# One core: the expert rows of a mixture-of-experts layer summed by TensorE in the last stage

## The chip, the core and the metric

The kernel runs on one core of a Trainium2 chip. The metric is the device time of one execution in microseconds (us). The core's engines are named as in the profile: PE (TensorE, matrix products; PEld is its weight load), DVE (VectorE), ACT (ScalarE), POOL (GpSimd) and SP (SyncE, which here only issues transfers). Each engine works through its own queue in order; engines wait for each other through semaphores.

## What is computed

One decoder layer for 512 prompt rows and 32 sample rows of width 1024 (`D`). Only the end matters here: every row was sent to 8 of 64 experts (`TOP_K = 8`), each expert's answer comes back as one row of 1024, a shared expert adds a ninth, and the sum is gated, added to the residual and normalised:

```python
outs = lax.map(expert_block, ...)                                   # gated expert answers
routed = jnp.zeros_like(h).at[tok].add(outs.reshape(m_rows, d))     # sum of 8 rows for each token
shared = (jax.nn.silu(h @ w_sh_gate) * (h @ w_sh_up)) @ w_sh_down
ff = routed + shared
x = x + g2 * ff
y = rms_norm(x, g_final)
```

All of it is fp32.

## The kernel before, in words

There are four stages, each a block of its own: one program for each engine, and at the block's end all five engines meet before any goes on. Stage 3 (the block of line 1251) ends with the expert loop: PE multiplies gathered rows by the expert weights, which SP streams into `stream`; ACT and DVE scale the two halves of the answer (L1452, L1667) and POOL scatters it with an indirect transfer to `expert_rows` in HBM (L1352, semaphores `scat`). After the loop POOL waits for all scatters and gathers (L1355 to L1358); the other engines fall out of their loops and wait at the block's end.

Stage 4 (`stage_4`, block of line 1830) is the last part. It takes the rows in five tiles, in `order = [NPT, 0, 1, 2, 3]`: first the 32 sample rows, then four tiles of 128 prompt rows. `j` counts the tiles in that order, `t` is the tile. For each tile:

- SP loads the 8 expert rows of every token from HBM into a ring of three places in `stream`, as two transfers of four rows each (L1838, semaphores `first_in` and `second_in`). Place `j % 3` is loaded again for tile `j` once tile `j - 3` is wholly finished (`y_ok`).
- PE adds the shared row `ysh` and expert rows 0 to 3 in PSUM, by products with the identity matrix, in two halves of 512 columns (L1878 and L1880): ten products for a tile. The profile has each fp32 product as two passes.
- POOL adds row 7 to row 6 in place (`last_two`, L1849). DVE adds rows 4 and 5 (L1899), then that sum and POOL's (L1903), then PE's sum out of PSUM (L1905).
- DVE multiplies by the gate (L1909), adds the residual (L1910), forms the mean of squares (L1911, L1912); POOL takes the inverse root (L1857); DVE scales by it and by `g_final` (L1915). Most DVE steps wait for the step before (`step`).
- ACT's queue issues the store of the tile (L1865).

The ring covers the floats of `stream` in which stage 3 keeps its expert weights. `work` holds three tiles of 1024 columns; two of them are the outputs `y`.

Of the kernel before, what the change touches and what calls it, by code (L numbers as in the profile page):

```python
# [20 lines left out]
ALU = mybir.AluOpType  # L21
ACT = mybir.ActivationFunctionType
AX = mybir.AxisListType

P = 128
D = 1024
# [4 lines left out]
NPT = SEQ // P  # L31
NT = NPT + 1
# [7 lines left out]
NE, TOPK, NGRP, GSZ = 64, 8, 8, 8  # L40
# [26 lines left out]
def rows(t):  # L67
    return P if t < NPT else NS
# [67 lines left out]
def layer(nc, io):  # L136
    ctx = ExitStack()

    def sem(name):
        return ctx.enter_context(nc.semaphore(name))  # L140
# [4 lines left out]
    psum = ctx.enter_context(nc.psum_tensor("psum", [P, 8, 512], F32))  # L145
# [4 lines left out]
    expert_rows = nc.dram_tensor("expert_rows", (NTOK * TOPK, D), F32, kind="Internal").ap()  # L150
# [3 lines left out]
    stream = keep("stream", [P, 96 * 256])  # L154
# [906 lines left out]
    def stage_3():  # L1061
# [66 lines left out]
        gu_in = [sem(f"s3_gu_in{i}") for i in range(2)]  # L1128
        dn_in = [sem(f"s3_dn_in{i}") for i in range(2)]
        gath = [sem(f"s3_gath{i}") for i in range(2)]  # L1130
        scat = [sem(f"s3_scat{i}") for i in range(2)]
        ROUNDS = -(-TRIPS // 3)
        v_step = sem("s3_v_step")
# [2 lines left out]
        room = h2T[:, :, :].rearrange("p k n -> p (k n)")  # L1136
        gate2 = room[:, 0:2 * D].rearrange("p (a n) -> p a n", a=2)
        gfin = room[:, 2 * D:3 * D]

        def trips(eng):  # L1140

# [109 lines left out]
        with nc.Block() as block:  # L1251
            @block.sync
            def _(sp):
# [32 lines left out]
                def down_weights(i, c):  # L1286

                    b, here = 6 * i + c, dn_in[c % 2]
                    for j in range(LANES):
                        e, new = expert_of(sp, b, j), is_new(b, j)  # L1290
                        with sp.If(new > 0):
                            sp.wait_ge(s["dn"], 2 * b - 2 + DN0)
                            load_down(sp, wslot[c % 2][j], weights_of("w_exp_down", e), here)
                        with sp.If(new < 1):
                            sp.wait_ge(s["dn"], 2 * b - 2 + DN0)
                            sp.sem_inc(here, 16)
# [3 lines left out]
                with sp.Fori(0, ROUNDS) as i:  # L1300
                    for h in range(3):
                        with sp.If(nb > 3 * i + h):
                            gate_up_weights(i, 2 * h + 1)
                            sp.wait_ge(s["go"], 3)
                            down_weights(i, 2 * h)
                            with sp.If(nb > 3 * i + h + 1):
                                gate_up_weights(i, 2 * h + 2)
                            down_weights(i, 2 * h + 1)

            @block.gpsimd  # L1310
            def _(pool):
# [358 lines left out]
            def _(pe):  # L1670
# [142 lines left out]
                    pe.transpose(psum[:, n, 0:P], ident, ident).then_inc(s["xt_ps"], 1)  # L1813
                pe.wait_ge(dn_in[1], 32 * nb)
                down_lanes(pe, 1, lambda n: pe.wait_ge(s[("out_lo", "out_hi")[n]], blocks - 1 + NT))
        stage_4(x2, ysh, gate2, gfin, room[:, 3 * D:3 * D + 3 * NT].rearrange("p (a t) -> p a t", a=3), work)
        st.close()

    def stage_4(x2, ysh, gate2, gfin, ss, work):
        ring = stream[:, 0:3 * TOPK * D].rearrange("p (s k n) -> p s k n", s=3, k=TOPK)  # L1820
        H = TOPK // 2
        order = [NPT, *range(NPT)]
        two_ok, sums, sum_read, y_ok, ms, rs = (sem(f"s4_{n}") for n in ("two_ok", "sums", "sum_read", "y_ok", "ms", "rs"))
        first_in = [sem(f"s4_first{i}") for i in range(3)]
        second_in = [sem(f"s4_second{i}") for i in range(3)]
        y_out = [sem(f"s4_y_out{i}") for i in range(2)]
        v_step = sem("s4_v_step")
        rows_of = expert_rows.rearrange("(n k) d -> n k d", k=TOPK)

        with nc.Block() as block:  # L1830
            @block.sync
            def _(sp):
                for j, t in enumerate(order):
                    r = rows(t)
                    if j >= 3:
                        sp.wait_ge(y_ok, j - 2)
                    for a, signal in ((0, first_in), (H, second_in)):
                        sp.dma_start(ring[0:r, j % 3, a:a + H, :],  # L1838
                                     rows_of[t * P:t * P + r, a:a + H, :]).then_inc(signal[j % 3], 16)
                sp.wait_ge(stored, 16 * n_stores[0])  # L1840

            @block.gpsimd
            def _(pool):
                def last_two(j):

                    r = rows(order[j])
                    pool.wait_ge(second_in[j % 3], 16 * (j // 3 + 1))
                    a, b = ring[0:r, j % 3, TOPK - 2, :], ring[0:r, j % 3, TOPK - 1, :]
                    pool.tensor_tensor(a, a, b, ALU.add).then_inc(two_ok, 1)  # L1849

                last_two(0)
                for j, t in enumerate(order):
                    r = rows(t)
                    if j + 1 < NT:
                        last_two(j + 1)
                    pool.wait_ge(ms, j + 1)
                    pool.tensor_tensor(ss[0:r, 2, t:t + 1], ss[0:r, 1, t:t + 1], cst[0:r, C_POW:C_POW + 1], ALU.pow).then_inc(rs, 1)  # L1857

            @block.scalar
            def _(act):  # L1860
                for j, t in enumerate(order):
                    act.wait_ge(y_ok, j + 1)
                    dst = (io["y_prompt"][0, t * P:(t + 1) * P, :] if t < NPT else
                           io["y_sample"].rearrange("b t n -> (b t) n"))
                    act.dma_start(dst, work[0:rows(t), j % 2, :]).then_inc(y_out[j % 2], 16)  # L1865
                act.wait_ge(y_out[0], 3 * 16)
                act.wait_ge(y_out[1], 2 * 16)

            @block.tensor
            def _(pe):  # L1870
                for j, t in enumerate(order):
                    r = rows(t)
                    pe.wait_ge(first_in[j % 3], 16 * (j // 3 + 1))
                    if j >= 2:
                        pe.wait_ge(sum_read, j - 1)
                    for n in range(2):
                        cols = slice(n * 512, (n + 1) * 512)
                        pe.matmul(psum[0:r, 2 * (j % 2) + n, :], ident[0:r, 0:r], ysh[0:r, t, cols], start=True, stop=False)  # L1878
                        for k in range(H):
                            last = pe.matmul(psum[0:r, 2 * (j % 2) + n, :], ident[0:r, 0:r], ring[0:r, j % 3, k, cols],  # L1880
                                             start=False, stop=(k == H - 1))
                    last.then_inc(sums, 1)

            @block.vector
            def _(v):
                n_step = [0]

                def step(ins):
                    n_step[0] += 1
                    ins.then_inc(v_step, 1)  # L1890
                    v.wait_ge(v_step, n_step[0])

                for j, t in enumerate(order):
                    r, b = rows(t), 2 * (j % 2)
                    y = work[0:r, j % 2, :]
                    v.wait_ge(second_in[j % 3], 16 * (j // 3 + 1))
                    if j >= 2:
                        v.wait_ge(y_out[j % 2], 16 * (j // 2))
                    step(v.tensor_tensor(y, ring[0:r, j % 3, H, :], ring[0:r, j % 3, H + 1, :], ALU.add))  # L1899
                    for k in range(H + 2, TOPK - 1):  # L1900
                        if k == TOPK - 2:
                            v.wait_ge(two_ok, j + 1)
                        step(v.tensor_tensor(y, y, ring[0:r, j % 3, k, :], ALU.add))  # L1903
                    v.wait_ge(sums, j + 1)
                    step(v.tensor_tensor(y, psum[0:r, b:b + 2, :].rearrange("p a n -> p (a n)"), y, ALU.add))  # L1905
                    v.sem_inc(sum_read, 1)  # L1906
                    if j == 0:
                        v.wait_ge(last_in, 48)
                    step(v.tensor_tensor(y, y, gate2[0:r, t // NPT, :], ALU.mult))  # L1909
                    step(v.tensor_tensor(x2[0:r, t, :], x2[0:r, t, :], y, ALU.add))  # L1910
                    step(v.tensor_tensor_reduce(y, x2[0:r, t, :], x2[0:r, t, :], 1.0, 0.0, ALU.mult, ALU.add, ss[0:r, 0, t:t + 1]))  # L1911
                    step(v.tensor_scalar(ss[0:r, 1, t:t + 1], ss[0:r, 0, t:t + 1], 1.0 / D, EPS, ALU.mult, ALU.add))  # L1912
                    v.sem_inc(ms, 1)  # L1913
                    v.wait_ge(rs, j + 1)
                    v.scalar_tensor_tensor(y, x2[0:r, t, :], ss[0:r, 2, t:t + 1], gfin[0:r], ALU.mult, ALU.mult).then_inc(y_ok, 1)  # L1915

    kv = ExitStack()
    keeps = {n: kv.enter_context(nc.sbuf_tensor("sb_" + n, [P, NT, W], F32)) for n in "kv"}
# [34 lines left out]
```

## Time and profile before

| | us |
|---|---|
| median of three runs | 1372.69 (1372.29 to 1375.23) |
| the profiled execution, its own time | 1369.98 |
| its span, first to last instruction | 1368.1 |
| start of the last block's work | 1291.36 |
| last block, to the end of the span | 76.8 |

The span is what the views of the trace measure; 1.88 us of the profiled execution's time lie outside it. In the views a time is a start in us from the start of the span, followed by the duration; "idle before" is how long the engine had nothing to run ahead of the instruction, and "<-" names what ended that. PEclk is the clock granted to TensorE as a share of 2.4 GHz: 0.50 is 1.2 GHz. A duration of a matmul in the trace reaches past the start of the next one, since matmuls are pipelined, so that the pace of PE is the distance between starts.

### The profile page before, as it was taken

The page shows a single profiled execution, that of the slowest core. Times are in us where ns is not written, and L with a number is a line of the kernel's source. Part 1 is how long each engine was busy: PE and PEld are TensorE (multiplying, and loading weights), DVE is VectorE, ACT ScalarE, POOL GpSimd, SP SyncE. Part 2 cuts the span into 40 slices and gives each one's busy share as a digit, 9 for nine tenths or more (in the row PEclk, how much of TensorE's full clock was granted, in tenths as well). Part 3 has the DMA queues.
Part 4 walks back from the last instruction along what each step waited for, and adds up shares of the span by engine and source line. Part 5 has one row for each costly group of instructions (what it writes and reads, how often), then busy time and mean ns, then how long its engine had stood idle before and what let it go on. Part 6 is the DMA issues. An engine that isn't in the chain of part 4 may idle for free. (4 is left out here: it accounts for less than half of the span.)

```text
span 1368.1 us, 19378 instructions
## 1 busy us (share of the span) xinstructions
PE 1242.2 (91%) x5889; PEld 539.7 (39%) x5889; DVE 446.0 (33%) x1158; ACT 215.7 (16%) x422; POOL 148.1 (11%) x154
## 2 busy tenths in 40 slices
PE   3899999899985999889999989998999998999395
PEld 1344344566751444333333333333333333333132
DVE  2122221233440444832322332222232322232158
ACT  2100000322330221111111111111111111111100
POOL 2000000000000201001111111111111111111121
PEclk9999999755797999999999999999999999999777
DMA  9964100650299600189978999899899779777384
GB/s 330 379 246 187 63 2 33 248 203 1 58 303 285 239 31 20 52 332 380 395 297 328 379 420 406 343 371 414 317 390 397 292 297 419 290 273 265 98 340 193
DMA packets 65533, 352.87 MB, mean 258 GB/s; under 512 B 11538, under 2 KB 11538, under 8 KB 32230
## 3 DMA queue, kind: packets, MB, share of 16 engines
q1 hardware_dynamic: 48526, 311.15, 59.6%
q0 software_dynamic: 15680, 37.05, 7.1%
q10 hardware_dynamic: 1240, 3.78, 0.8%
q8 instruction: 22, 0.36, 0.1%
q14 instruction: 65, 0.53, 0.1%
HBM read 337.24 MB, written 34.13 MB: 271 GB/s over the span
## 5 line engine op out<-in xcount | busy, mean ns | idle before, releaser
L1221 PE MATMUL psum<-sb_stream,sb_convg 128*64 128x512 f32 x1664 | 376.4, 606 | 22.3 <-DMA sb_stream<-w_exp_up 20.8
L1221 PEld LDWEIGHTS psum<-sb_stream,sb_convg 128*64 128x64 f32 x1664 | 119.5, 140 | 235.7 <-issue 234.2
L1247 PE MATMUL psum<-sb_stream,sb_aT 128*64 128x512 f32 x832 | 190.0, 598 | 0.0
L1352 POOL DMA_INDIRECT expert_rows<-sb_attn,sb_row x52 | 52.3, 1005 | 542.6 <-DVE sb_token L1181 287.3
L1639 DVE TENSOR_TENSOR sb_aT<-psum,sb_aT 128x256 f32<-128x256 f32 x53 | 22.5, 425 | 229.9 <-ACT sb_aT L1425 229.9
L1247 PEld LDWEIGHTS psum<-sb_stream,sb_aT 128*64 128x64 f32 x832 | 55.1, 136 | 95.4 <-issue 89.2
L614 PE MATMUL psum<-sb_hT,sb_stream 128*128 128x512 f32 x192 | 86.3, 605 | 2.7 <-DMA sb_stream<-w_in 2.7
L1667 DVE TENSOR_SCALAR sb_attn<-psum,sb_now_gate 128x512 f32<-128x512 f32 x52 | 39.0, 751 | 148.9 <-PE psum L1247 148.9
L678 PE MATMUL psum<-sb_stream,sb_hT 128*128 128x512 f32 x192 | 86.2, 606 | 0.0
L1425 ACT ACTIVATE sb_aT<-psum 128x256 f32<-128x256 f32 x53 | 20.4, 384 | 387.2 <-PE psum L1221 385.9
L1195 PEld LDWEIGHTS psum<-sb_cst,sb_work 128*128 128x128 f32 x424 | 51.3, 194 | 43.0 <-issue 43.0
L1189 POOL DMA_INDIRECT sb_work<-h_rows,sb_token x55 | 55.9, 1015 | 86.2 <-DVE sb_token L1181 62.3
L1195 PE MATMUL psum<-sb_cst,sb_work 128*128 128x128 f32 x424 | 61.4, 288 | 0.0
L614 PEld LDWEIGHTS psum<-sb_hT,sb_stream 128*128 128x128 f32 x192 | 36.4, 193 | 49.7 <-issue 46.2
L678 PEld LDWEIGHTS psum<-sb_stream,sb_hT 128*128 128x128 f32 x192 | 36.4, 193 | 49.1 <-issue 49.1
L1452 ACT ACTIVATE sb_attn<-psum,sb_now_gate 128x512 f32<-128x512 f32 x52 | 35.7, 687 | 90.0 <-PE psum L1247 90.0
L1158 DVE TENSOR_TENSOR sb_oh<-sb_convg,sb_blk 128x640 bf16<-128x640 f32 x56 | 46.2, 825 | 0.0
L1154 DVE TENSOR_TENSOR sb_blk<-sb_attn,sb_cst 128x5 f32 (+1 forms) x112 | 18.6, 166 | 81.7 <-issue 81.7
L965 PE MATMUL psum<-sb_kT,sb_qT 64*128 64x128 f32 (+3 forms) x64 | 44.2, 800 | 0.7 <-ACT sb_kT L799 0.7
L1880 PE MATMUL psum<-sb_stream,sb_cst 128*128 128x512 f32 (+1 forms) x80 | 44.6, 709 | 0.0
L1205 DVE COPY sb_convg<-psum 128x512 f32<-128x512 f32 x54 | 37.4, 692 | 20.7 <-PE psum L1195 20.7
L568 PE MATMUL psum<-sb_stream,sb_cT 128*32 128x512 f32 x192 | 23.8, 634 | 17.2 <-DMA sb_stream<-w_ada 17.2
(298 smaller groups left out, 1140.7 us busy)
## 6 DMA issues: line engine op xcount, KB each, us to landing
sb_stream<-w_exp_gate SPq DMA_DIRECT2D x65, 1024.0 KB
sb_stream<-w_exp_up SPq DMA_DIRECT2D x65, 1024.0 KB
sb_stream<-w_exp_down SPq DMA_DIRECT2D x65, 1024.0 KB, 10.5
sb_stream<-w_ada SPq DMA_DIRECT2D x12, 2048.0 KB, 18.5
sb_stream<-expert_rows SPq DMA_DIRECT2D x8, 2048.0 KB, 13.3
sb_stream<-w_in SPq DMA_DIRECT2D x6, 2048.0 KB, 14.9
sb_stream<-cache_k SPq DMA_DIRECT2D x8, 1024.0 KB, 25.3
sb_stream<-cache_v SPq DMA_DIRECT2D x8, 1024.0 KB, 14.2
```

The costliest lines, as they stand in the source:

```text
L614: last = pe.matmul(psum[:, 3 + i % 2, :], ring[:, j % 3, k, m * P:(m + 1) * P], hT[:, k, 0:SEQ], start=(k == 0), stop=(k == KC - 1))
L678: last = pe.matmul(psum[:, i % 3, :], hT[:, k, t * P:(t + 1) * P], ring[:, n % 3, k, :], start=(k == 0), stop=(k == KC - 1))
L965: pe.matmul(psum[:, n % 3, 0:(i + 1) * P], qT[lo:lo + HD, h // 2, i * P:(i + 1) * P], kT[lo:lo + HD, h // 2, 0:(i + 1) * P], start=True, s ...
L1158: v.tensor_tensor(oh[:, u, :, :].rearrange("p t (j n) -> p t j n", j=LANES), lane[:, tl * P:(tl + 1) * P].rearrange("p (j n) -> p j n", j= ...
L1189: pool.indirect_dma_start(xg[:, u, :], None, h_rows, bass.IndirectOffsetOnAxis(ap=token[:, u, :], axis=0), bounds_check=last_row, oob_is_e ...
L1195: last = pe.transpose(psum[:, 1 + k // 4, (k % 4) * P:(k % 4 + 1) * P], xg[:, u, k::KC], ident)
L1205: v.tensor_copy(xT[:, 4:8, :], psum[:, 2, :].rearrange("p (k n) -> p k n", k=4)).then_inc(s["xt_v"], 1)
L1221: last = pe.matmul(psum[lo:lo + LANE, 0, :].rearrange("p (a n) -> p a n", a=2), xT[:, k, lo:lo + LANE], gu[j][:, k, :, :], start=(k == 0), ...
L1247: last = pe.matmul(psum[lo:lo + LANE, 4 + n, :], hidT[:, k, lo:lo + LANE], dn[j][:, k, n * 512:(n + 1) * 512], start=(k == 0), stop=(k == 1))
L1352: pool.indirect_dma_start(expert_rows, bass.IndirectOffsetOnAxis(ap=row[:, u, :], axis=0), out[:, u, :], None, bounds_check=last_expert_ro ...
L1667: v.tensor_scalar(out[:, u, 512:], psum[:, 5, :], now_gate[:, u:u + 1], None, ALU.mult).then_inc(s["out_hi"], 1)
L1880: last = pe.matmul(psum[0:r, 2 * (j % 2) + n, :], ident[0:r, 0:r], ring[0:r, j % 3, k, cols], start=False, stop=(k == H - 1))
```

## The change

1. The loads of the ring move out of `stage_4` into `load_rows`. SP issues the first three tiles at the end of its stage 3 program, once both `scat` semaphores show all scatters landed, ahead of the block's end. The other two tiles are issued in stage 4, each when PE's sum of an earlier tile is complete (`added`), and no longer when that tile is finished (`y_ok`).
2. PE adds all eight expert rows and the shared row: 18 products for a tile where there were 10. POOL's `last_two` and DVE's three additions are gone.
3. DVE multiplies PSUM by the gate in one step into a third tile of `work`; residual and mean of squares are as before.
4. The last scaling is split: ACT scales the row by the inverse root (`activation` with `Copy`), DVE multiplies by `g_final` (`finish`), one tile late: `finish(j - 1)` stands behind the statistics of tile `j`.
5. The stores move from ACT's queue to SP's, behind all loads.

```diff
+        def load_rows(eng, j):
+            t, h = last_order[j], TOPK // 2
+            r = rows(t)
+            for a, signal in ((0, first_in), (h, second_in)):
+                eng.dma_start(last_ring[0:r, j % 3, a:a + h, :], rows_of[t * P:t * P + r, a:a + h, :]).then_inc(signal[j % 3], 16)
...
                             down_weights(i, 2 * h + 1)
+                for u in range(2):
+                    sp.wait_ge(scat[u], 16 * nb)
+                for j in range(3):
+                    load_rows(sp, j)
...
             def _(sp):
                 for j, t in enumerate(order):
-                    r = rows(t)
-                    if j >= 3:
-                        sp.wait_ge(y_ok, j - 2)
-                    for a, signal in ((0, first_in), (H, second_in)):
-                        sp.dma_start(ring[0:r, j % 3, a:a + H, :],
-                                     rows_of[t * P:t * P + r, a:a + H, :]).then_inc(signal[j % 3], 16)
+                    if j + 3 < NT:
+                        sp.wait_ge(added, j + 1)
+                        load_rows(sp, j + 3)
+                for j, t in enumerate(order):
+                    sp.wait_ge(y_ok, j + 1)
+                    dst = (io["y_prompt"][0, t * P:(t + 1) * P, :] if t < NPT else
+                           io["y_sample"].rearrange("b t n -> (b t) n"))
+                    sp.dma_start(dst, work[0:rows(t), j % 2, :]).then_inc(y_out[j % 2], 16)
...
             def _(act):
                 for j, t in enumerate(order):
-                    act.wait_ge(y_ok, j + 1)
...
+                    r = rows(t)
+                    act.wait_ge(rs, j + 1)
+                    if j >= 2:
+                        act.wait_ge(y_out[j % 2], 16 * (j // 2))
+                    act.activation(work[0:r, j % 2, :], x2[0:r, t, :], ACT.Copy, scale=ss[0:r, 2, t:t + 1]).then_inc(scaled, 1)
...
             def _(pe):
                 for j, t in enumerate(order):
-                    r = rows(t)
-                    pe.wait_ge(first_in[j % 3], 16 * (j // 3 + 1))
+                    r, bank = rows(t), 2 * (j % 2)
                     if j >= 2:
                         pe.wait_ge(sum_read, j - 1)
-                    for n in range(2):
-                        cols = slice(n * 512, (n + 1) * 512)
-                        pe.matmul(psum[0:r, 2 * (j % 2) + n, :], ident[0:r, 0:r], ysh[0:r, t, cols], start=True, stop=False)
-                        for k in range(H):
-                            last = pe.matmul(psum[0:r, 2 * (j % 2) + n, :], ident[0:r, 0:r], ring[0:r, j % 3, k, cols],
-                                             start=False, stop=(k == H - 1))
-                    last.then_inc(sums, 1)
+                    for a, arrived in ((0, first_in), (H, second_in)):
+                        pe.wait_ge(arrived[j % 3], 16 * (j // 3 + 1))
+                        for n in range(2):
+                            cols = slice(n * 512, (n + 1) * 512)
+                            if a == 0:
+                                pe.matmul(psum[0:r, bank + n, :], ident[0:r, 0:r], ysh[0:r, t, cols], start=True, stop=False)
+                            for k in range(a, a + H):
+                                last = pe.matmul(psum[0:r, bank + n, :], ident[0:r, 0:r], ring[0:r, j % 3, k, cols],
+                                                 start=False, stop=(k == TOPK - 1))
+                    last.then_inc(added, 1)
...
             def _(v):
...
+                def finish(j):
+                    r = rows(order[j])
+                    y = work[0:r, j % 2, :]
+                    v.wait_ge(scaled, j + 1)
+                    v.tensor_tensor(y, y, gfin[0:r], ALU.mult).then_inc(y_ok, 1)
+
+                v.wait_ge(last_in, 48)
                 for j, t in enumerate(order):
                     r, b = rows(t), 2 * (j % 2)
...
+                    y = work[0:r, 2, :]
+                    v.wait_ge(added, j + 1)
+                    step(v.tensor_tensor(y, psum[0:r, b:b + 2, :].rearrange("p a n -> p (a n)"), gate2[0:r, t // NPT, :], ALU.mult))
                     v.sem_inc(sum_read, 1)
...
                     v.sem_inc(ms, 1)
-                    v.wait_ge(rs, j + 1)
-                    v.scalar_tensor_tensor(y, x2[0:r, t, :], ss[0:r, 2, t:t + 1], gfin[0:r], ALU.mult, ALU.mult).then_inc(y_ok, 1)
+                    if j:
+                        finish(j - 1)
+                finish(NT - 1)
```

## Rows read from the trace of the kernel before

**Rows 1.** Chain that ended last, stage 4: start us, us, what.
```profile
1291.36 5.00 DMA sb_stream<-expert_rows
...
1306.85 6.84 PE psum L1880 x8
...
1332.80 1.23 DVE sb_work L1899
...
1343.76 1.23 DVE sb_work L1899
...
1363.79 1.28 DVE sb_work L1915
```

**Rows 2.** Timeline of PE, stage 4: start us, us, instruction, xcount, idle before.
```profile
1296.40 1.91 PE L1878 MATMUL psum<-sb_bc,sb_cst 32*32 32x512 f32 x2 [19.82 <-DMA sb_stream<-expert_rows]
...
1313.60 2.08 PE L1878 MATMUL psum<-sb_bc,sb_cst 128*128 128x512 f32 x2
...
1320.69 1.02 PE L1878 MATMUL psum<-sb_bc,sb_cst 128*128 128x512 f32 x2
...
1329.27 1.02 PE L1878 MATMUL psum<-sb_bc,sb_cst 128*128 128x512 f32 x2
...
1337.86 1.02 PE L1878 MATMUL psum<-sb_bc,sb_cst 128*128 128x512 f32 x2
```

**Rows 3.** Stretches of stage 4: us, PE busy (instructions), PEclk, DMA share, GB/s.
```profile
1282.00:1296.40 14.40, 0.00 (x0) 0.50 0.34 73
1296.40:1313.60 17.20, 17.20 (x20) 0.50 0.97 395
1313.60:1319.40 5.80, 5.80 (x8) 0.53 0.66 280
1319.40:1342.00 22.60, 22.60 (x54) 1.00 0.80 319
```

**Rows 4.** Block end of stage 3 (L1251): engine, operation, ns, start us.
```profile
L1251 DVEq DRAIN  x1: 24/24/24, 1279.8 to 1279.8; - x1
...
L1251 POOLq DRAIN  x1: 8802/8802/8802, 1282.3 to 1282.3; - x1
L1251 SPq DRAIN  x1: 13/13/13, 1285.4 to 1285.4; - x1
...
L1251 PEldq EVENT_SEMAPHORE  x1: 51/51/51, 1291.3 to 1291.3; - x1
```

**Rows 5.** Timeline of stage 4, DVE and POOL.
```profile
1313.78 1.21 DVE L1905 TENSOR_TENSOR sb_work<-psum,sb_work 32x1024 f32<-32x1024 f32 x1 [10.18 <-PE psum L1880]
...
1335.69 2.35 POOL L1849 TENSOR_TENSOR sb_stream<-sb_stream 128x1024 f32<-128x1024 f32 x1 [4.12 <-DMA sb_stream<-expert_rows]
...
1336.69 2.44 DVE L1909 TENSOR_TENSOR sb_work<-sb_work,sb_h2T 128x1024 f32<-128x1024 f32 x1
...
1357.76 1.22 DVE L1905 TENSOR_TENSOR sb_work<-psum,sb_work 128x1024 f32<-128x1024 f32 x1
1359.13 1.23 DVE L1909 TENSOR_TENSOR sb_work<-sb_work,sb_h2T 128x1024 f32<-128x1024 f32 x1
...
1363.21 0.55 POOL L1857 TENSOR_TENSOR sb_h2T<-sb_h2T,sb_cst 128x1 f32<-128x1 f32 x1 [9.20 <-DVEq L1913]
1363.79 1.28 DVE L1915 SCALAR_TENSOR_TENSOR sb_work<-sb_x,sb_h2T 128x1024 f32<-128x1024 f32 x1 [0.72 <-POOL sb_h2T L1857]
```

**Rows 6.** ACT scaling a 1024-wide row tile in stage 1 (L323): ns min/median/max.
```profile
L323 ACT ACTIVATE sb_xh<-sb_xh,sb_ss x5: 1132/1147/1158, 25.4 to 32.6; 128x1024 f32<-128x1024 f32 x4, 32x1024 f32<-32x1024 f32 x1
```

**Rows 7.** Timeline of PE, stage 3: gate and up products without and with idle before.
```profile
926.36 8.78 PE L1221 MATMUL psum<-sb_stream,sb_convg 128*64 128x512 f32 x32 [2.32 <-DMA sb_stream<-w_exp_up]
...
1139.94 7.06 PE L1221 MATMUL psum<-sb_stream,sb_convg 128*64 128x512 f32 x32
...
1156.70 9.72 PE L1221 MATMUL psum<-sb_stream,sb_convg 128*64 128x512 f32 x32 [4.33 <-DMA sb_stream<-w_exp_up]
```

**Rows 8.** Loads and stores of stage 4 (L1838, L1865): us from issue to landing.
```profile
DMA to landing us min/median/max: 5.0/12.4/25.9
...
DMA to landing us min/median/max: 2.6/4.5/9.5
```

More of the change, by code:

```diff
@@ L1130, in stage_3 @@
         gath = [sem(f"s3_gath{i}") for i in range(2)]
+        first_in = [sem(f"s4_first{i}") for i in range(3)]
+        second_in = [sem(f"s4_second{i}") for i in range(3)]
         scat = [sem(f"s3_scat{i}") for i in range(2)]
@@ L1138, in stage_3 @@
         gfin = room[:, 2 * D:3 * D]
+        rows_of = expert_rows.rearrange("(n k) d -> n k d", k=TOPK)
+        last_ring = stream[:, 0:3 * TOPK * D].rearrange("p (s k n) -> p s k n", s=3, k=TOPK)
+        last_order = [NPT, *range(NPT)]
+        def load_rows(eng, j):
[3 more added lines that the diff above has]
+                eng.dma_start(last_ring[0:r, j % 3, a:a + h, :], rows_of[t * P:t * P + r, a:a + h, :]).then_inc(signal[j % 3], 16)
         def trips(eng):
@@ L1815, in _, with stage_4 @@
                 down_lanes(pe, 1, lambda n: pe.wait_ge(s[("out_lo", "out_hi")[n]], blocks - 1 + NT))
-        stage_4(x2, ysh, gate2, gfin, room[:, 3 * D:3 * D + 3 * NT].rearrange("p (a t) -> p a t", a=3), work)
+        stage_4(x2, ysh, last_ring, last_order, first_in, second_in, load_rows, gate2, gfin, room[:, 3 * D:3 * D + 3 * NT].rearrange("p (a t) -> p a t", a=3), work)
         st.close()
-    def stage_4(x2, ysh, gate2, gfin, ss, work):
-        ring = stream[:, 0:3 * TOPK * D].rearrange("p (s k n) -> p s k n", s=3, k=TOPK)
+    def stage_4(x2, ysh, ring, order, first_in, second_in, load_rows, gate2, gfin, ss, work):
         H = TOPK // 2
[L1822 to L1825, printed above, removed]
+        added, sum_read, scaled, y_ok, ms, rs = (sem(f"s4_{n}") for n in ("added", "sum_read", "scaled", "y_ok", "ms", "rs"))
         y_out = [sem(f"s4_y_out{i}") for i in range(2)]
         v_step = sem("s4_v_step")
-        rows_of = expert_rows.rearrange("(n k) d -> n k d", k=TOPK)
         with nc.Block() as block:
@@ L1833, in _ @@
                 for j, t in enumerate(order):
-                    r = rows(t)
-                    if j >= 3:
-                        sp.wait_ge(y_ok, j - 2)
-                    for a, signal in ((0, first_in), (H, second_in)):
-                        sp.dma_start(ring[0:r, j % 3, a:a + H, :],
-                                     rows_of[t * P:t * P + r, a:a + H, :]).then_inc(signal[j % 3], 16)
+                    if j + 3 < NT:
[6 more added lines that the diff above has]
+                    sp.dma_start(dst, work[0:rows(t), j % 2, :]).then_inc(y_out[j % 2], 16)
+                sp.wait_ge(y_out[0], 3 * 16)
+                sp.wait_ge(y_out[1], 2 * 16)
                 sp.wait_ge(stored, 16 * n_stores[0])
@@ L1843, in _ @@
             def _(pool):
[L1844 to L1851, printed above, removed]
                 for j, t in enumerate(order):
                     r = rows(t)
-                    if j + 1 < NT:
-                        last_two(j + 1)
                     pool.wait_ge(ms, j + 1)
@@ L1861, in _ @@
                 for j, t in enumerate(order):
-                    act.wait_ge(y_ok, j + 1)
[L1863 to L1867, printed above, removed]
+                    r = rows(t)
[3 more added lines that the diff above has]
+                    act.activation(work[0:r, j % 2, :], x2[0:r, t, :], ACT.Copy, scale=ss[0:r, 2, t:t + 1]).then_inc(scaled, 1)
             @block.tensor
@@ L1891, in step @@
                     v.wait_ge(v_step, n_step[0])
+                def finish(j):
[4 more added lines that the diff above has]
+                v.wait_ge(last_in, 48)
                 for j, t in enumerate(order):
                     r, b = rows(t), 2 * (j % 2)
[L1895 to L1905, printed above, removed]
+                    y = work[0:r, 2, :]
+                    v.wait_ge(added, j + 1)
+                    step(v.tensor_tensor(y, psum[0:r, b:b + 2, :].rearrange("p a n -> p (a n)"), gate2[0:r, t // NPT, :], ALU.mult))
                     v.sem_inc(sum_read, 1)
-                    if j == 0:
-                        v.wait_ge(last_in, 48)
-                    step(v.tensor_tensor(y, y, gate2[0:r, t // NPT, :], ALU.mult))
                     step(v.tensor_tensor(x2[0:r, t, :], x2[0:r, t, :], y, ALU.add))
```

## The prediction

> **What bounds the kernel now.** The change touches only the end of stage 3 and stage 4, so I read first the chain of waits from 1291 us on, then PE's timeline there, then the granted clock by stretches, and last the block end before it. The chain [rows 1] shows three bounds in turn. First a wait for the first load: 5.00 us from the issue at 1291.36. Then PE alone: from 1296.40 through the 20 passes of the 32-row tile, DVE starting on PSUM only when the last is done. Then DVE to the end: its first addition of one tile starts at 1332.80 and that of the next at 1343.76, 10.96 us a tile. PE is quicker there: its tiles start at 1320.69, 1329.27 and, behind the next, 1337.86 [rows 2], 8.58 us for 20 passes, so 0.429 us a pass; it is ahead and waits for loads or for PSUM. Before that it is slow: the 32-row tile's 20 passes take 1296.40 to 1313.60, 17.2 us or 0.86 us a pass, at a granted clock of 0.50, that is 1.2 GHz [rows 2, 3]. The clock is 0.50 in all 14.4 us without work before, stays there through those 17.2 us in which PE is busy throughout, and is 1.00 from 1319.40, 5.8 us after the first 128-row pass [rows 3]. So a pass over 512 columns costs 0.429 or about 0.855 us, with 32 rows as with 128: the number of passes counts, not the rows.
>
> **Part 1, the earlier loads.** All engines leave stage 3 together at 1291.3, because POOL's drain runs from 1282.3 for 8.80 us; SP was at its own drain at 1285.4, with the scatters landed, since POOL reaches its drain only behind its waits for them [rows 4]. So SP can issue about 5.9 us sooner. The first load takes 5.0 us [rows 1, 8] and lands about 1290.5, before the block ends. The change leaves POOL's drain alone, so PE can't start before about 1291.4: 5.0 us gained on the 1296.40. Bounds: 5.0, and 0 if SP comes to its issues as late as now (the trace has no SP transfer behind that loop exit). I take 5.0: SP passes from its last loop test to its drain at 1285.4 without a pause. The six issues cost the other queues nothing; SP has nothing else there. The three tiles are 9.4 MB, 24 us at the 395 GB/s of [rows 3], all landed by about 1310, when PE is still on the first tile.
>
> **Part 2, PE adds everything.** A tile goes from 10 products to 18, so from 20 passes to 36, five tiles make 180.
> - The 32-row tile: 36 passes at 0.855 = 30.8 us, if the clock does as in [rows 3]. From 1291.4 to 1322.2.
> - The next tile: 5.8 us at 0.50, which hold 6.8 passes, then 29.2 passes at 0.429 = 12.5; together 18.3, to 1340.5. Bounds for the slow piece: blocks of 32 passes of stage 3 that took 7.06 us take 8.78 and 9.72 when PE idled before them, 1.7 and 2.7 us lost [rows 7]; 5.8 us at half pace lose 2.9. I keep 2.9, the row of this very place; the other end is 1.2 us less.
> - Three tiles of 36 x 0.429 = 15.4: 46.3 us, to 1386.8.
> What runs beside: DVE per tile now has the gate product, residual, squares and finish, about 4.7 + 1.3 us, well under 15.4; loads of tiles 3 and 4 are issued at 1322 and 1340 and have 33 us or more until PE wants them, against a worst landing of 25.9 [rows 8]. So DVE's three additions (1.22 us each [rows 5]) and POOL's 2.35 us one leave a chain that no longer sets the end; they give nothing back. Nor does the DVE step that took 2.44 instead of 1.23 us beside POOL's addition [rows 5]. The ring given back at `added` hides nothing either: PE is late, not the loads. DVE reads one pair of PSUM banks while PE fills the other; it is done some 1.3 us into a tile of 15.4.
>
> **Parts 3 to 5, the tail.** After PE's last pass (0.3 us to DVE: 20 passes of 0.855 from 1296.40 end at 1313.5, and DVE's L1905 starts at 1313.78 [rows 5]), the same five DVE steps and POOL's root take 1363.79 - 1359.13 = 4.66 us [rows 5], with the PSUM product priced as the PSUM addition L1905, 1.22 against 1.23. Then ACT's scaling, 1.15 us [rows 6], and DVE's product 1.23, with 0.1 for two hand-overs: 2.5 where there was one step of 1.28. `finish(3)`, 1.2 us, stands ahead on DVE but ends while POOL and ACT work. Bound for ACT: 1.13 to 1.16, the same form on the same shape. The store: 1365.07 to 1368.1 is 3.0 us now and stays, on SP's queue, where nothing is queued behind it but the end; landings of stores lie between 2.6 and 9.5 us [rows 8], the last one near the low end. Tail: 0.3 + 4.66 + 2.5 + 3.0 = 10.5 us.
>
> **Sum.** 1386.8 + 10.5 = 1397.3 against a span of 1368.1: 29.2 us more. The profiled execution itself took 1369.98, so 1399.2 on its basis; it lies 2.7 below the median of the runs, 1372.69, to which I add the 29.2: **1401.9 us**, 2.1% slower.
>
> **A rule that speaks against this.** [rows 3] show 17.2 us of PE busy without a gap and the clock at 0.50 to their end. The Trainium skill, "TensorE: Matmul & The Clock Gate", Part 1, holds that the clock's gate opens after sustained matmul activity, which it puts as a time and not as a number of matmuls. By it the first tile would run at full pace after its beginning, and the sum would be that of the first rival below. The trace disagrees in this stretch.
>
> **Rivals.**
> - **The clock rises inside the 32-row tile.** For it: restarts in stage 3 lose only 1.7 to 2.7 us [rows 7], and the tile now lasts longer. Against it: the 17.2 us at 0.50. If it rises soon after the start, all 180 passes take 77.2 + 2.9 = 80.1 us in place of 95.4, 15.3 less: 1386.6. If it rises only beyond the 17.2 us that the trace already shows slow, 9.7 us at most are saved (6.8 on the other 16 passes and the 2.9 of the next tile): 1392.2 to 1401.9.
> - **The first start comes later than now.** If the loads ahead of the block end hold up POOL's drain until they are in, at about 1310, the start slips by 18 us: 1420. Against it: the drain now runs 8.8 us with almost nothing in flight, so it doesn't wait for transfers.
> - **Not slower: PE's passes cost less than they do now.** All nine rows of a half use the same identity, and the passes on a PSUM bank follow each other directly. If the pace of 0.429 us were that of the weight loads and their issue, and not of the 512 columns, it could fall. It decides at 0.37 us a pass: 180 of them within 66 us, from 1291.4 to 1357.6, end the span at 1368.1, if the clock is also full. Against it: the time of a pass doubles with the halved clock [rows 2, 3], and now as then all passes of a tile have the same weights. At the 0.429 of the rows even a full clock from the first pass leaves 1291.4 + 77.2 + 10.5 = 1379.1, still 11 us slower. A gain to 1365 is the most I would give it.
> - **The change doesn't start its loads early** (SP held up): in part 1's bound, up to 5.0 us on top, 1406.9; it belongs to the forecast's range.
>
> **How the numbers follow.** Forecast 0.78, with its own range 1398 to 1409: down 1.2 for the shorter slow piece and 2.7 for the profiled execution's basis, up 5.0 for loads not earlier and 2.5 for the highest run of before. Clock up at once 0.08 (1386.6), clock up late in the first tile 0.06 (1392.2 to 1401.9), later start 0.05 (1420), cheaper passes 0.03 (1365 to 1375). The range for 8 in 10, 1392 to 1409, takes the forecast and the late rise of the clock, and leaves out 0.16. Faster or slower counts beyond 0.2%, about what a measurement of this kernel can tell; of the cheaper passes I give 0.02 to faster and 0.01 to the same; all else is slower, 0.97.
>
> **What would show it.** PE uninterrupted from about 1291.4 to 1387, with 36 passes in each tile: 30.8 us for the first at clock 0.50, 18 for the second, 15.4 for the others. DVE idle before each PSUM product, released by PE; a chain of waits that is PE from the first load to the last tile. Six loads issued at about 1285.5, the last two tiles' long before PE wants them. A tail of some 10 us after PE's last pass. Wrong would be: a clock of 1.00 within the first tile, a start of PE away from 1291.4, a pass other than 0.43 or 0.86 us, or PE idle between tiles.

## The result, and the profile after

The changed kernel takes 1400.45 us (median of four runs, 1395.51 to 1400.89) against 1373.52 of the kernel before. The ratio over all runs is 1.0187, 95% interval 1.0161 to 1.0213; the quotient of the two medians alone would be 1.0196. Forecast were 1401.9 us for the median. The profiled execution took 1400.1 us with a span of 1398.3; forecast were 1399.2 and 1397.3.

The chain that ended last, from the block's end on (start us, us, what), answers to [rows 1]:

```profile
1292.16 1.88 PE psum L1885 x2
...
1302.57 20.48 PE psum L1887 x24
...
1362.26 10.31 PE psum L1887 x24
...
1372.60 1.24 DVE sb_work L1911
...
1377.33 14.87 issue
...
1392.81 1.16 ACT sb_work L1872
...
1393.99 1.22 DVE sb_work L1904
```

Where DVE's additions stood in the chain of before, there is PE from the first pass on. The chain leaves PE at 1372.60 only because the view goes on from the root of the tile before last and puts the wait for the last tile's sum, the 14.87 us, down as "issue"; PE's own timeline shows what ran in it (start us, us, instruction; to be read beside [rows 2]):

```profile
1292.16 1.88 PE L1885 MATMUL psum<-sb_bc,sb_cst 32*32 32x512 f32 x2 [14.77 <-PEq L1264]
...
1322.98 2.08 PE L1885 MATMUL psum<-sb_bc,sb_cst 128*128 128x512 f32 x2
...
1341.50 1.02 PE L1885 MATMUL psum<-sb_bc,sb_cst 128*128 128x512 f32 x2
...
1356.95 1.02 PE L1885 MATMUL psum<-sb_bc,sb_cst 128*128 128x512 f32 x2
...
1372.40 1.02 PE L1885 MATMUL psum<-sb_bc,sb_cst 128*128 128x512 f32 x2
```

These are the starts of the five tiles. The 32-row tile takes 1292.16 to 1322.98, 30.8 us; the next 18.5; then 15.45 each, until DVE takes the last sum at 1388.05. Nothing stands between the tiles. The stretches (us, PE busy, PEclk, DMA share, GB/s) answer to [rows 3]:

```profile
1292.20:1323.00 30.80, 30.80 (x37) 0.50 0.67 273
1323.00:1329.00 6.00, 6.00 (x8) 0.50 0.83 319
1329.00:1341.50 12.50, 12.50 (x30) 1.00 0.43 182
1341.50:1388.00 46.50, 46.50 (x109) 1.00 0.29 116
```

The clock stays at 0.50 over all of the 32-row tile and for 6 us of the next, as before, only that the tile is now nearly twice as long. Loads fall to a DMA share of 0.29 while PE works: nobody waits for them. The last tile on DVE, and what DVE waited for:

```profile
1388.05 1.22 DVE L1911 TENSOR_TENSOR sb_work<-psum,sb_h2T 128x1024 f32<-128x1024 f32 x1 [10.00 <-PE psum L1887]
...
1392.25 1.25 DVE L1904 TENSOR_TENSOR sb_work<-sb_work,sb_h2T 128x1024 f32<-128x1024 f32 x1
1393.99 1.22 DVE L1904 TENSOR_TENSOR sb_work<-sb_work,sb_h2T 128x1024 f32<-128x1024 f32 x1 [0.49 <-ACT sb_work L1872]
```

DVE, which was the bound in [rows 1] with 10.96 us a tile, is idle for 10.00 us before each of the last three sums. The end of stage 3 (engine, operation, ns, start us), for [rows 4]:

```profile
L1264 POOLq DRAIN  x1: 8802/8802/8802, 1283.1 to 1283.1; - x1
...
L1264 PEldq EVENT_SEMAPHORE  x1: 51/51/51, 1292.1 to 1292.1; - x1
```

POOL's drain is to the nanosecond as long as before, 8802 ns, with the loads running beside it; it is 8802 ns in all ten traces of this study. SP issued its first load at 1286.93.

The moment at which stage 3 ends is not the same in all executions, although its expert loop is the same code in all of them: 1287.4 to 1299.0 us in the traces of this study. So experiments are compared by the **length of the last stage**, from the block's end (PE's release there) to the end of the span, beside the time of the same execution (all in us, each from one trace):

| kernel | block's end | span | last stage | time of this execution |
|---|---|---|---|---|
| before | 1291.3 | 1368.1 | 76.8 | 1369.98 |
| changed | 1292.1 | 1398.3 | 106.2 | 1400.1 |
| early loads only | 1297.1 | 1368.7 | 71.6 | 1370.51 |
| 32-row tile last | 1291.1 | 1393.4 | 102.3 | 1395.3 |
| first tile over 128 partitions | 1292.3 | 1381.7 | 89.4 | 1383.51 |
| no rows 4 to 7 on PE | 1291.7 | 1355.6 | 63.9 | 1357.52 |
| folded 32-row tile | 1292.9 | 1375.5 | 82.6 | 1377.35 |
| ring given back at the tile's end | 1287.4 | 1392.0 | 104.6 | 1393.87 |
| sum shared out, 24 passes | 1293.5 | 1357.4 | 63.9 | 1359.27 |
| sum shared out, 20 passes | 1299.0 | 1361.6 | 62.6 | 1363.52 |

The change made the last stage 29.4 us longer; for the span 29.2 were forecast.

### The profile page after: what moved, and what is told of

It reads as the page before. It is cut to its first block and busy times, and to the rows that moved or that the text cites. A ratio compares the mean times of both kernels' runs of the same rounds, so it can differ in the third digit from the quotient of the medians.

```text
span 1398.3 us, 19515 instructions
## 1 busy us (share of the span) xinstructions
PE 1282.7 (92%) x5969; PEld 554.5 (40%) x5969; DVE 422.5 (30%) x1143; ACT 221.2 (16%) x427; POOL 135.2 (10%) x149
## 5 line engine op out<-in xcount | busy, mean ns | idle before, releaser
L1887 PE MATMUL psum<-sb_stream,sb_cst 128*128 128x512 f32 (+1 forms) x160 | 86.0, 699 | 0.0
L1887 PEld LDWEIGHTS psum<-sb_stream,sb_cst 128*128 128x128 f32 (+1 forms) x160 | 30.7, 192 | 54.3 <-issue 54.3
## 6 DMA issues: line engine op xcount, KB each, us to landing
sb_stream<-w_ada SPq DMA_DIRECT2D x12, 2048.0 KB, 18.5
```

What stands on the lines that cost most here:

```text
L1887: last = pe.matmul(psum[0:r, bank + n, :], ident[0:r, 0:r], ring[0:r, j % 3, k, cols], start=False, stop=(k == TOPK - 1))
```

## The experiments

**Part 1 alone.** The kernel before, with the first three tiles issued by SP at the end of stage 3:

```diff
...
                             down_weights(i, 2 * h + 1)
+                for u in range(2):
+                    sp.wait_ge(scat[u], 16 * nb)
+                for j in range(3):
+                    load_rows(sp, j)
...
```

> The kernel before with only the first part of the change: SP issues the first three tiles of the ring at the end of its stage 3 program; sums, ring release, scaling and stores as before. Theory (PE waits 5.0 us for its first load before, and everything behind it moves along): PE starts at the block's end, about 5 us after the point where POOL's drain ends now, the 32-row tile takes 17.2 us and DVE's chain follows unchanged: 4 to 5 us less than before, about 1369 us. Rival (the loads, not PE, set the place of the later tiles, or the clock rises by so much later): under 1 us of gain, 1373 us.

Measured: 1368.67 us against 1371.52, ratio 0.9979, interval 0.9953 to 1.0006. By the times alone, it may have gained nothing. The trace shows a gain:

```profile
1297.17 1.88 PE L1890 MATMUL psum<-sb_bc,sb_cst 32*32 32x512 f32 x2 [15.13 <-PEq L1264]
```

PE starts 0.1 us behind the block's end, and the last stage is 71.6 us instead of 76.8, 5.2 less. So in this one trace the first part is worth about what the forecast took for it, 5.0; the interval of the times, whose centre is 2.9 us, is too wide to confirm it.

**PE without rows 4 to 7.** The changed kernel, with their products left out (these rows are missing from the output) but not the loads:

```diff
-                    for a, arrived in ((0, first_in), (H, second_in)):
+                    for a, arrived in ((0, first_in),):
...
+                            if n:
+                                pe.wait_ge(second_in[j % 3], 16 * (j // 3 + 1))
...
```

> The changed kernel with PE's products of expert rows 4 to 7 left out, so these rows are missing from the output; all loads and waits for them, the DVE and ACT steps and the stores stay. 20 passes for a tile in place of 36. Theory (PE's passes set the pace and nothing else does): 16 passes less at 0.855 us and 64 less at 0.429 us are 41 us less, about 1359 us, PE still without a gap or with small gaps for the last loads. Rival (loads, or the longer way through ACT, take over as the bound when PE is lighter): 1370 us or more, with PE waiting for loads.

Measured: 1357.52 us (one run), the last stage 42.3 us shorter than the changed one. With 20 passes a tile PE still has no gap for loads, and each DVE step on a sum still waits for PE. The whole loss and more hangs on the 16 added passes; loads, ACT's step and the stores would carry a stage of 64 us.

**First tile over 128 partitions.** One name changed: PE runs the same 36 passes for the first tile over 128 rows, with an identity of 128 columns as weights in place of one of 32; nobody reads the sums of the 96 rows more.

```diff
-                    r, bank = rows(t), 2 * (j % 2)
+                    r, bank = P, 2 * (j % 2)
```

> The changed kernel with one number changed: PE sums the first tile over all 128 partitions instead of 32 (the same 36 passes of 512 columns; the 96 rows beyond hold old values and nobody reads their sums). Theory (the clock follows what PE runs): the clock rises 3.5 to 6 us into the first tile, that tile takes 17 to 18.5 us in place of 30.8, the next 15.45: 15 us less, about 1385 us. Rival (the clock is late in this stage for a reason that is not in the passes): no change, 1400 us.

Measured: 1383.51 us. The stretches of PE (columns as above):

```profile
1292.40:1295.70 3.30, 3.28 (x4) 0.53 0.84 273
1295.70:1309.50 13.80, 13.80 (x34) 1.00 1.02 431
...
```

The clock is 1.00 from 1295.7, 3.3 us after the first pass, and the first tile takes 17.0 us in place of 30.8. The last stage is 16.8 us shorter. The half clock of the first tile is thus neither the stage's beginning nor the loads beside it (their DMA share is higher here): it goes with the passes of 32 rows and 32 columns of weights. The edit changes rows and columns together, so which of the two counts isn't shown. Of the 16.8 us the first tile gives 13.8; the rest is the second tile, which starts at the full clock.

**The 32-row tile last.**

```diff
-        last_order = [NPT, *range(NPT)]
+        last_order = [*range(NPT), NPT]
```

> The changed kernel with the order of the tiles turned: four tiles of 128 rows first, the 32-row tile last. Theory (the slow 30.8 us of the first tile are the clock's, which stayed at 0.50 because of what PE did, and the clock rises 3.5 to 6 us into the first 128-row tile): the first tile takes 18 to 19 us, three more 15.45 each; if the clock then holds through the 32-row tile, that takes 15.4 too and the time is about 1386 us; if it falls back within that tile, up to 1401. Rival (the clock rises a fixed time after the stage begins, whatever the rows): the first 30 us stay slow in this order too, 1400 us.

Measured: 1395.3 us, inside the expected range, with the clock falling back. The stretches of PE:

```profile
1293.90:1298.00 4.10, 4.10 (x6) 0.58 1.03 440
1298.00:1357.50 59.50, 59.50 (x139) 1.00 0.62 244
1357.50:1362.40 4.90, 4.90 (x12) 0.98 0.00 0
1362.40:1383.00 20.60, 20.60 (x26) 0.50 0.06 25
```

The first tile is quick in this order too, which speaks against a rise at a fixed time. But the clock falls back: the 32-row tile starts at 1357.58 at 1.00, and from about 1362.4 on its passes run at 0.50 to the end, with PE busy throughout. The first load, now 2 MB, also lands 2.7 us behind the block's end. So the gain of the other order, 3.9 us of the stage, is far from the 16.8 of the run before, and a PE already at the full clock saved the 32-row tile only its first 4.9 us.

**The 32-row tile folded.** Its expert rows are loaded as 128 partitions (four experts of 32 rows), and one product with a stacked identity, which the constants already hold, sums four of them: 12 passes in place of 36.

```diff
...
+                            if r < P:
+                                last = pe.matmul(psum[0:r, bank + n, :], fold, ring[:, j % 3, a // H, cols], start=False, stop=(a > 0))
+                                continue
...
```

> The changed kernel with the 32-row tile folded: its 8 x 32 expert rows are loaded as two sets of 128 partitions (four experts each) and one product with a stacked identity sums four rows at once, so the tile needs 12 passes in place of 36, 8 of them over 128 partitions. Theory (passes set the pace, and the clock falls or stays low over passes on 32 partitions): the first tile takes 8 to 10.5 us in place of 30.8, and if the clock rises in it the next takes 15.5: 20 to 24 us less than the changed kernel, 1376 to 1380 us, still slower than before. Rival (with the first tile short, PE has to wait for the 2 MB halves of the next ones): PE gaps before the second and third tile and 1385 us or more.

Measured: 1377.35 us. The tile takes 10.2 us (1293.01 to 1303.21), the next ones 15.5 each, no gaps. The granted clock is 0.50 up to 1302.5, nearly to the tile's end, though eight of its passes run over 128 partitions. This is the shortest last stage here with PE adding everything, 82.6 us, and it is still 5.8 longer than that of the kernel before (the time of this single run, 1377.35, lies among the runs of before, 1369.93 to 1379.30): four tiles of 36 passes are 61.8 us by themselves.

**The ring given back when a tile is finished**, as in the kernel before:

```diff
-                        sp.wait_ge(added, j + 1)
-                        load_rows(sp, j + 3)
+                        pass
                 for j, t in enumerate(order):
                     sp.wait_ge(y_ok, j + 1)
+                    if j + 3 < NT:
+                        load_rows(sp, j + 3)
...
```

> The changed kernel with the ring places given back as before, when a tile is finished (y_ok), not at PE's sum; all else as changed. Theory (PE is the late one, the earlier return hides nothing): the last two tiles' loads are issued some 22 us later, land about when PE wants them, and cost at most 2 to 3 us each: 1400 to 1405 us. Rival (the earlier return is what feeds PE in the changed kernel): PE waits 10 us or more before each of the last two tiles, 1420 us.

Measured: 1393.87 us, the last stage 104.6. The two loads are issued at 1340.95 and 1356.40, where PE wants the tiles at 1350.72 and 1366.17, and PE has no gap before either. Giving the places back at the sums is worth nothing in the changed kernel. The 1400 to 1405 us expected were missed: the loads cost nothing, stage 3 ended 4.7 us earlier than in the changed kernel's trace, and the second tile took 16.9 us in place of 18.5, since the clock rose earlier in it.

**The sum shared out again.** Early loads, folded tile, ACT's scaling and SP's stores as above; PE adds the shared row and rows 0 to 4, POOL row 7 to row 6, DVE those to row 5 and PE's sum to that; places given back when DVE has read PE's sum:

```diff
...
+                        step(v.tensor_tensor(y, ring[0:r, j % 3, 5, :], ring[0:r, j % 3, 6, :], ALU.add))
+                        v.wait_ge(added, j + 1)
+                        step(v.tensor_tensor(y, psum[0:r, b:b + 2, :].rearrange("p a n -> p (a n)"), y, ALU.add))
...
```

> A combination: the early loads, the split scaling and stores of the change and the folded 32-row tile, but the sum shared out again: PE adds the shared row and expert rows 0 to 4 (24 passes for a tile), POOL row 7 to row 6, DVE those to row 5 and the whole to PE's; ring places given back when DVE has read PE's sum. Theory (the bound is whichever engine has most for a tile): PE 10.3 us a tile, DVE about 8 to 10, loads 10.6: PE done about 1344, end about 1356, 11 to 15 us less than before (ratio 0.990 to 0.992). Rival (POOL's addition holds DVE up as in the kernel before, DVE sets the pace at 11 us or more): 1362 us or more, within 8 us of before.

Measured: 1359.41 us, 0.9892 of the kernel before (1373.45 in these runs), interval 0.9865 to 0.9919. Timeline of PE, starts of the last two tiles, and DVE on the sum of the last:

```profile
1325.03 1.02 PE L1899 MATMUL psum<-sb_bc,sb_cst 128*128 128x512 f32 x2
...
1335.33 1.02 PE L1899 MATMUL psum<-sb_bc,sb_cst 128*128 128x512 f32 x2
...
1345.91 1.22 DVE L1932 TENSOR_TENSOR sb_work<-psum,sb_work 128x1024 f32<-128x1024 f32 x1 [2.45 <-PE psum L1904]
```

10.30 us a tile on PE, without gaps, and DVE waits 1.6 to 3.5 us for each sum: nearly balanced, with PE by a little as the bound. This version beats both kernels, the one before by 1.1%.

**The same with 20 passes**, one more addition on DVE. This is the division of the sum that the kernel before has: shared row and rows 0 to 3 on PE, one addition on POOL, three on DVE.

> As the combination with 24 passes, but PE adds the shared row and rows 0 to 3 (20 passes for a tile, as before) and DVE makes one more addition. Theory (the bound is whichever engine has most for a tile): PE 8.6 us, DVE 9.5 to 11.5 with POOL beside it, so DVE sets the pace: about 1356 to 1362 us, the same or up to 5 us behind the 24 passes. Rival (PE's passes are what counts): 6 us less than with 24 passes.

Measured: 1361.01 us, ratio 0.9888, interval 0.9848 to 0.9927; the last stage 62.6 us against 63.9. DVE waits for none of PE's sums of the 128-row tiles; its own steps on them start at 1329.45, 1340.32 and 1350.13, 10.9 and 9.8 us apart, so DVE is the bound, as expected. PE's passes per tile fell by 4 and the stage by only 1.3 us. The two divisions can't be told apart by their times.

Since the sum is divided as in the kernel before, this run also shows where the gain over that kernel comes from. PE's first and second tile, and a step of DVE on a sum, without a wait:

```profile
1299.11 1.88 PE L1899 MATMUL psum<-sb_bc,sb_cst 32*32 32x512 f32 x2 [15.17 <-PEq L1269]
...
1309.22 1.13 PE L1899 MATMUL psum<-sb_bc,sb_cst 128*128 128x512 f32 x2
...
1329.45 1.22 DVE L1933 TENSOR_TENSOR sb_work<-psum,sb_work 128x1024 f32<-128x1024 f32 x1
```

PE starts 0.1 us behind the block's end where it was 5.1 ([rows 2] and [rows 4]), and the folded first tile takes 10.1 us for 17.2 [rows 2]. That is 5.0 and 7.1 of the 14.2 us by which the last stage is shorter; what the other 2.1 come from (the clock, the split scaling, the earlier return of the ring) isn't separated. A new division of the sum has no part in it.

## Why the forecast was right

- **What bounds the stage.** That PE takes over from DVE was the main step. The chain is PE, DVE waits 10.00 us for a sum, and leaving out 16 of 36 passes gives 42.3 us back (41 expected before that run).
- **The price of a pass.** 0.429 us and about 0.855, the distances between starts of [rows 2], held in every tile over one identity: 15.45 us for 36, 30.8 for 36 at the half clock. (Only the folded tile, which changes between two sets of weights, took 5.50 us for its first six passes, 0.92 each at the half clock; why isn't shown.) The prediction calls 1320.69, 1329.27 and 1337.86 starts of tiles; they are starts of the second halves of three tiles in a row, 20 passes apart all the same, so the price is right. The mean durations of the trace (some 0.6 to 0.7 us) would have been the wrong price.
- **The clock.** It did in the longer tile what [rows 3] showed for the shorter. It stayed at 0.50 through 30.8 us of busy PE, and the rival of an early rise, 1386.6, falls. The rise came 6.0 us into the second tile (5.8 taken), so that tile took 18.5 us for 18.3. That this fits so well is partly luck: at the same change from 32 rows to 128 the second tile lost 2.8 us to the clock in the kernel before and 3.1 here, but 1.4 with the early loads only, 2.0 without rows 4 to 7 and 1.5 with the ring given back late. The Trainium skill, "TensorE: Matmul & The Clock Gate", Part 1, has the clock rise after sustained matmul activity. The trace disagrees here: 30.8 us of PE busy at 0.50, and in the order with the 32-row tile last the clock even fell during uninterrupted work.
- **The earlier loads.** Mechanism right, the moment of the issue a little off. SP's first issue came at 1286.93, behind the 1285.5 taken, 0.8 of it since stage 3 itself ended later in this execution. If its landing was the shortest of this trace, 5.1 us, it was there at about 1292.0, just before the block's end at 1292.1; PE started at 1292.16 instead of 1291.4. The later start is stage 3's, not the change's, but hardly any of the 0.8 us that the forecast had left between landing and block's end remained.
- **The rival of a later start** falls: POOL's drain is 8802 ns with the loads beside it as without.
- **The rival of cheaper passes** falls: 0.429 us, with 36 passes over the same weights in a row.
- **The early return of the ring** was costed at nothing, and is worth nothing. The forecast's "33 us or more" from the issue of the last loads until PE wants them holds only for the fourth tile; by its own starts the fifth has 30.8, and the trace has 30.7 (1341.69 to 1372.40). That is still more than the worst landing of 25.9.
- **The tail** was right in size. 10.3 us from DVE's last sum at 1388.05 to the end, for a forecast of 10.5 counted from PE's last pass, 0.3 us earlier. ACT's scaling took 1.15 us as in [rows 6], DVE's product 1.22, and the last product of the tile before (1392.25) ended while ACT worked. Parts 3 to 5 weren't run by themselves; only their place in the chain is shown.
- **The number.** 1400.45 us for 1401.9 is in part luck: stage 3's end alone moves by several us from one execution to the next. The length of the last stage, 106.2 us with 105.9 forecast from 1291.4 to the end, is the better test, and it is one trace.

Open are the gain of the early loads by time (5.2 us in one trace, an interval over the runs that includes no change), and whether the rows or the columns of weights keep the clock low. The changed kernel's run of 1395.51 has no trace; an earlier end of stage 3, as in the run with the ring given back late (1287.4), would make such a time, but that isn't shown for it.

## What to carry to other kernels

Price an identity product as what it is, a full fp32 product of 512 columns: here it costs four passes (1.7 us) for 1024 columns at full clock where DVE adds them in 1.22 us, so PE is a help only for as many rows as fit beside the other engines' share. Before moving work off the bound, multiply the receiver's price by the number of tiles: DVE's 10.96 us a tile became PE's 15.45. And when a gain seems to lie in transfers, look at who is late: the ring's earlier return gave nothing, because PE was late, while the first loads, for which PE did wait, gave about 5 us. The two versions with a last stage 13 and 14 us shorter than before got most of it from that earlier start and from a first tile of fewer passes; dividing the sum another way than before made no difference that the runs show.

## What the runs showed of the hardware

With the 32-row tile last, the granted clock of TensorE fell from 1.00 to 0.50 in the midst of uninterrupted passes, 4.9 us into the tile of 32 rows and 32 columns of weights, and stayed there for the remaining 20.6 us; as many passes over 128 rows and 128 columns had it at 1.00 from 3.3 us on. The folded tile, eight passes over 128 partitions into 32 columns and four over 32 partitions, had it at 0.50 for the first 9.5 of its 10.2 us. The time of a pass doesn't depend on the rows in itself: ten passes of that last 32-row tile took 4.32 us at 1.00 (1357.58 to 1361.90), as ten passes over 128 rows do (4.29). Yet in the changed kernel the tile of 32 rows took almost twice as long as one of 128.
